# Hybrid encoder step: ScalarE alone empties the attention output bank, the mix moves, the next rows are turned in seven banks, evictions lag a slot

## The edit

- **Output bank of attention A.** ScalarE copies both halves (`finish`), behind the slot's sigmoids and one slot earlier than `finish_lo` was called; GpSimd adds them a slot later (`finish_add`). The next head's first mix waits for ScalarE's copies (`o_out`) alone. SyncE's store of the head is called a slot later. There is one buffer for the sum instead of two.
- **Output bank of attention B.** The same: `o_copy` copies both halves and goes ahead of `exps`, `o_add` moves to GpSimd, the mix waits for the copies (`wo_out`).
- **Order in the sweep.** `pe_slot` issues the mix ahead of the projection tiles. On VectorE and GpSimd the evictions and weight splits come one slot later, behind the attention's work of that slot; ScalarE's stay. The first slot's scores go behind its projection tiles.
- **Order in the window stage.** The chunk is cut in three parts: four tiles, scores, one tile (`MIX_TILE` = 5), the mix, three tiles. In the last group: first piece, scores, two tiles of the second, the mix, six tiles. The turn of the WV chunk moves from the end of slot 2 to slot 3, behind the scores. VectorE makes the low parts of the probabilities ahead of the gate eviction.
- **Next rows.** Six of the eight units are turned ahead of the last chunk, each in a bank of its own (`XBANK` names banks 3 to 7 and 2), and two behind it. `x_hi` waits until the last chunk's matmuls have read the tile that it overwrites (`x_read`). The sample's rows are scaled in slot 12 instead of 13 and turned in bank 5. `WSLOTS` is 15. The projection's first chunk waits for each tile's low part by the new count `x_done`.
- **Queues.** `load_first` is issued in slot 12 instead of at the end of the window stage.
- **Last stage.** `BEGIN` is 8 instead of 14; the last head's add goes to GpSimd.

The diff, cut:

```diff
-    def finish_lo(self, act, t):
-        e = t.h % 2
+    def finish(self, act, t):
         act.wait_ge(self.mixed, t.tile + 1)
-        if t.head >= 2:
-            act.wait_ge(self.o_stored[e], 16 * (t.head // 2))
-        act.activation(self.o_sum[e][HD:P, :], self.o_ps[HD:P, :], ACT.Copy).then_inc(self.o_lo_out, 1)
+        if t.head:
+            act.wait_ge(self.o_stored[(t.head - 1) % 2], 16 * ((t.head + 1) // 2))
+        act.activation(self.o_sum[0:HD, 0, :], self.o_ps[0:HD, :], ACT.Copy)
+        act.activation(self.o_sum[0:HD, 1, :], self.o_ps[HD:P, :], ACT.Copy).then_inc(self.o_out, 1)
...
-    def finish_add(self, dve, t):
-        e = t.h % 2
-        dve.wait_ge(self.o_lo_out, t.head + 1)
-        dve.tensor_tensor(self.o_sum[e][0:HD, :], self.o_ps[0:HD, :], self.o_sum[e][HD:P, :],
-                          ALU.add).then_inc(self.o_ready, 1)
+    def finish_add(self, pool, t):
+        pool.wait_ge(self.o_out, t.head + 1)
+        o = self.o_sum[0:HD]
+        pool.tensor_tensor(o[:, 0, :], o[:, 0, :], o[:, 1, :], ALU.add).then_inc(self.o_ready, 1)
...
-                pe.wait_ge(self.o_ready, t.head)
+                pe.wait_ge(self.o_out, t.head)
...
-        fill()
         if LEAD + LAG <= i:
             self.mix(pe, Tile(q, i - LEAD - LAG))
+        fill()
...
-        n = i - LEAD - LAG - 1
+        n = i - LEAD - LAG
...
     def act_slot(self, act, q, i):
         tiles = sweep_tiles(q)
-        if self.head_done(q, i):
-            self.finish_lo(act, self.head_done(q, i))
         if LEAD <= i < tiles + LEAD:
             self.back_hi(act, Tile(q, i - LEAD))
         if i < tiles:
             self.sigmoids(act, Tile(q, i))
+        if self.head_done(q, i):
+            self.finish(act, self.head_done(q, i))
     def dve_slot(self, dve, q, i):
...
-        if self.head_done(q, i):
-            self.finish_add(dve, self.head_done(q, i))
...
     def pool_slot(self, pool, q, i):
...
+        if self.head_done(q, i - 1):
+            self.finish_add(pool, self.head_done(q, i - 1))
...
+XBANK = [3, 4, 5, 6, 7, 2, 3, 4]
+XAHEAD = 6
...
-WSLOTS = NW + 2
+WSLOTS = NW + 1
 SCORE_AT, TURN_AT, MIX_AT = 3, 4, 5
+MIX_TILE = 5
...
-                        done = att.head_done(g - 1, i - 1)
+                        done = att.head_done(g - 1, i - 2)
...
-                    if w == WSLOTS and g < LASTG:
+                    if w == 12 and g < LASTG:
                         att.load_first(sp, g)
...
+            def o_add(ws):
+                pool.wait_ge(wo_out, ws + 1)
+                o = o_win[ws % 2]
+                pool.tensor_tensor(o[:, 0, :], o[:, 0, :], o[:, 1, :], ALU.add).then_inc(wo_ready, 1)
...
-                    pool.wait_ge(unit_ready, XLAST[g] + 1)
-                for i in range(beside(g) + 1):
+                    pool.wait_ge(x_turned, DT * (g + 1))
+                for i in range(beside(g) + 1 + (g > 0)):
                     if g:
                         att.pool_slot(pool, g - 1, i)
-                    for u in evac_units(g, i):
+                    for u in evac_units(g, i - (g > 0)):
                         if u.ends:
                             split_lo(C0 + u.c + 2)
+                if g:
+                    att.finish_add(pool, att.last_tile(g - 1))
...
+                    if window_step(w, MIX_AT) is not None:
+                        o_add(WSTEPS * g + window_step(w, MIX_AT))
...
+                act.wait_ge(x_turned, DT * g + dt + 1)
+                if g and dt < DT - 1:
+                    act.wait_ge(x_read, (DT - 1) * (g - 1) + dt + 1)
+                elif g:
+                    act.wait_ge(unit_ready, chunk_units(g - 1, NC - 1)[-1].n + 1)
+                act.activation(XH[:, dt, 0:SB], ps[XBANK[dt]][:], ACT.Copy, scale=gcol[:, dt:dt + 1])\
+                   .then_inc(x_hi_ready, 1)
...
-                act.activation(o_win[ws % 2][HD:P, :], o_ps[HD:P, :], ACT.Copy).then_inc(wo_lo, 1)
+                act.activation(o_win[ws % 2][:, 0, :], o_ps[0:HD, :], ACT.Copy)
+                act.activation(o_win[ws % 2][:, 1, :], o_ps[HD:P, :], ACT.Copy).then_inc(wo_out, 1)
...
+                    if window_step(w, MIX_AT) is not None:
+                        o_copy(WSTEPS * g + window_step(w, MIX_AT))
+                    if window_step(w, SCORE_AT) is not None:
+                        exps(WSTEPS * g + window_step(w, SCORE_AT))
...
-                    if window_step(w, SCORE_AT) is not None:
-                        exps(WSTEPS * g + window_step(w, SCORE_AT))
-                    if window_step(w, MIX_AT) is not None:
-                        o_copy(WSTEPS * g + window_step(w, MIX_AT))
...
+                    if w == NW - 1 and g + 1 < NSB:
+                        for dt in range(DT - 2):
+                            x_hi(g + 1, dt)
+                    if w == NW and g + 1 < NSB:
+                        for dt in range(DT - 2, DT):
                             x_hi(g + 1, dt)
...
-                for i in range(beside(g) + 1):
+                for i in range(beside(g) + 1 + (g > 0)):
                     if g:
                         att.dve_slot(dve, g - 1, i)
-                    for u in evac_units(g, i):
+                    for u in evac_units(g, i - (g > 0)):
                         evac(u)
                 if g:
-                    att.finish_add(dve, att.last_tile(g - 1))
...
-                    if 11 <= w < 11 + PAIRS:
-                        evac(chunk_units(g, NA + w - 1)[-1])
                     st = window_step(w, MIX_AT)
                     if st is not None:
                         for slot in range(2):
                             pt_lo_copy(WSTEPS * g + st, slot)
+                    if 11 <= w < 11 + PAIRS:
+                        evac(chunk_units(g, NA + w - 1)[-1])
...
-                    if window_step(w, MIX_AT) is not None:
-                        o_add(WSTEPS * g + window_step(w, MIX_AT))
...
-                u = XUNIT[g, dt]
-                ring_free(u)
                 pe.wait_ge(scaled, QB * (g + 1))
+                if dt >= XAHEAD:
+                    pe.wait_ge(x_done, DT * g + dt - XAHEAD + 1)
                 for j in range(QB):
-                    last = pe.transpose(ring[u.n % 2][:, j * P:(j + 1) * P], x[:, j, dt * P:(dt + 1) * P], s.ident[:])
-                last.then_inc(unit_ready, 1)
+                    last = pe.transpose(ps[XBANK[dt]][:, j * P:(j + 1) * P], x[:, j, dt * P:(dt + 1) * P], s.ident[:])
+                last.then_inc(x_turned, 1)
...
-                    if g:
+                    if g and i:
                         att.pe_slot(pe, g - 1, i, lambda: fill(i))
                     else:
                         fill(i)
+                    if g and i == 0:
+                        pe.wait_ge(x_done, DT * (g + 1))
+                        if g == LASTG:
+                            pe.wait_ge(x_done, DT * NSB + 1)
+                        att.pe_slot(pe, g - 1, 0, lambda: None)
...
-                for w in range(WSLOTS):
+                for w in range(NW):
                     if w == 0:
                         sums_q(g)
-                    units = chunk_units(g, NA + w) if w < NW else []
-                    if units:
-                        project(units[0], range(DT if g == LASTG else DT // 2))
-                    if w == 2:
-                        turn_back(g)
-                    if window_step(w, SCORE_AT) is not None:
-                        take_scores(g, window_step(w, SCORE_AT))
-                    if window_step(w, MIX_AT) is not None:
-                        if w == MIX_AT and g:
-                            pe.wait_ge(att.o_ready, HEADS * g)
-                        window_mix(g, window_step(w, MIX_AT))
-                    if units:
-                        project(units[-1], range(0 if g == LASTG else DT // 2, DT))
+                    if w == NW - 1 and g + 1 < NSB:
+                        pe.wait_ge(shifted, WSTEPS * (g + 1))
+                        pe.wait_ge(pt_lo_ready, 2 * WSTEPS * (g + 1))
+                        pe.wait_ge(wo_out, WSTEPS * (g + 1))
+                        pe.wait_ge(rows_ready, 10 * (g + 1))
+                        pe.wait_ge(v_hi_ready, 5 * (g + 1))
+                        for dt in range(XAHEAD):
+                            turn_x(g + 1, dt)
+                    pieces = chunk_units(g, NA + w)
+                    if len(pieces) == 1:
+                        parts = [(pieces[0], 0, DT // 2), (pieces[0], DT // 2, MIX_TILE), (pieces[0], MIX_TILE, DT)]
+                    else:
+                        parts = [(pieces[0], 0, DT), (pieces[1], 0, 2), (pieces[1], 2, DT)]
+                    for n, (u, a, b) in enumerate(parts):
+                        project(u, range(a, b))
+                        if n == 0 and w == 2:
+                            turn_back(g)
+                        if n == 0 and window_step(w, SCORE_AT) is not None:
+                            take_scores(g, window_step(w, SCORE_AT))
```

(20 more changed lines are left out.)

129 lines of the change are left out of this document (55 added, 74 removed).

## The program it belongs to

```python
# A: stick_breaking
z = einsum('bqhd,bkhd->bhqk', q, k) * HEAD_DIM ** -0.5
log_keep = where(mask, log_sigmoid(-z), 0.0)
after = cumsum(log_keep, axis=3, reverse=True) - log_keep
w = where(mask, exp(log_sigmoid(z) + after), 0.0)
out = einsum('bhqk,bkhd->bqhd', w, v)
# B: sink_attention, keys normalized, band of 192
s = einsum(q, k) * HEAD_DIM ** -0.5 - slopes * dist     # masked outside the band
m = maximum(max(s), sink);  p = exp(s - m)
p = p / (sum(p) + exp(sink - m));  out = einsum(p, v)
# combine
mixed = concatenate([sb_o * silu(sb_gate), win_o * silu(win_gate)])
y = x + mixed @ w_out
```

## Where the time went without the edit

| | |
|---|---|
| median of 3 runs | 1626.64 us |
| the profiled execution | 1627.97 us |
| its span, mean granted clock of TensorE | 1626.2 us, 0.937 |
| start, first projection | 0 to 101 us |
| window stages g = 0, 1, 2, 3 | 101 to 229.8, 344.5 to 475, 647 to 775.9, 1010 to 1156 |
| turns of the next rows | 229.8 to 241.8, 475 to 488.5, 775.9 to 788.2 |
| sweeps 0, 1, 2 beside projections | 241.8 to 344.5, 488.5 to 647, 788.2 to 1010 |
| sample stage | 1156 to 1214 |
| last sweep with output projection, tail | 1214 to 1557.7, to 1626.2 |

### Profiler output for the unedited kernel

How to read it: one execution, slowest core, us unless ns; L and a number is a source line. 1 busy time by engine, 2 the same in 40 slices (tenths; PEclk the granted TensorE clock), 3 DMA queues, 4 the chain that set the end, 5 groups by cost and what they waited for, 6 DMA issues and landing times. The chain is left out here.

```text
span 1626.2 us, 22624 instructions
## 1 busy us (share of the span) xinstructions
PE 1421.3 (87%) x7657; PEld 1192.8 (73%) x7657; DVE 954.4 (59%) x1517; ACT 889.6 (55%) x1886; POOL 753.9 (46%) x529
## 2 busy tenths in 40 slices
PE   4998979998978999898898999888633999999979
PEld 3887758887757788776787888888522788888857
DVE  3205745625746776276688886266232888888821
ACT  3426546636546776465587776354214666666610
POOL 1453425554425565443455565433516665455511
PEclk9999989999988999999899999999855999999999
DMA  3453554643554362354533432244216555555253
GB/s 103 127 171 107 155 155 144 194 152 107 148 155 129 112 196 81 130 156 140 152 112 105 152 117 75 61 139 124 84 36 204 149 152 158 172 150 155 88 127 109
DMA packets 236283, 214.77 MB, mean 132 GB/s; under 512 B 16256, under 2 KB 180680, under 8 KB 236168
## 3 DMA queue, kind: packets, MB, share of 16 engines
q1 hardware_dynamic: 236168, 213.32, 43.9%
HBM read 153.86 MB, written 59.51 MB: 131 GB/s over the span
## 5 line engine op out<-in xcount | busy, mean ns | idle before, releaser
L176 POOL TENSOR_TENSOR c_weight<-c_take,c_kept 128x512 f32<-128x512 f32 (+2 forms) x320 | 332.3, 1059 | 298.0 <-PE z_ps L254 111.8
L609 POOL TENSOR_TENSOR w_lo<-w_raw,w_hi 128x1024 fp32r<-128x1024 f32 x104 | 252.2, 2425 | 348.1 <-ACT w_hi L706 347.9
L1092 PE MATMUL ps<-XH,w_hi 128*128 128x512 f32 (+2 forms) x1040 | 389.2, 374 | 14.1 <-issue 9.5
L1093 PE MATMUL ps<-XL,w_hi 128*128 128x512 f32 (+2 forms) x1040 | 377.4, 363 | 0.0
L1094 PE MATMUL ps<-XH,w_lo 128*128 128x512 f32 (+2 forms) x1040 | 377.0, 362 | 0.0
L1092 PEld LDWEIGHTS ps<-XH,w_hi 128*128 128x128 f32 x1040 | 205.2, 197 | 44.8 <-issue 16.3
L1094 PEld LDWEIGHTS ps<-XH,w_lo 128*128 128x128 f32 x1040 | 204.2, 196 | 28.6
L1093 PEld LDWEIGHTS ps<-XL,w_hi 128*128 128x128 f32 x1040 | 205.3, 197 | 27.0
L706 ACT ACTIVATE w_hi<-w_raw 128x1024 fp32r<-128x1024 f32 x104 | 110.0, 1057 | 93.7 <-PE ps L1094 92.2
L194 ACT ACTIVATE c_w<-ps 128x512 fp32r<-128x512 f32 x192 | 100.1, 521 | 102.5 <-PE ps L254 101.7
L813 ACT ACTIVATE c_kept<-c_kept,b_shift 128x256 f32<-128x256 f32 x128 | 63.6, 498 | 130.2 <-DVE b_sink_in L976 130.2
(11 more groups left out here) (247 smaller groups left out, 2828.4 us busy)
## 6 DMA issues: line engine op xcount, KB each, us to landing
w_raw<-in_w_in SPq DMA_DIRECT2D x104, 512.0 KB, 4.1
c_k<-k_parts SPq DMA_DIRECT2D x80, 256.0 KB, 3.5
c_v<-v_parts SPq DMA_DIRECT2D x80, 256.0 KB, 2.9
c_weight<-in_x_prompt SPq DMA_DIRECT2D x16, 512.0 KB, 6.0
gateT<-sa SPq DMA_DIRECT2D x32, 256.0 KB, 4.4
v_parts<-rv SPq DMA_DIRECT2D x16, 512.0 KB, 3.7
c_q_hi<-q_parts SPq DMA_DIRECT2D x64, 128.0 KB, 3.5
c_q_lo<-q_parts SPq DMA_DIRECT2D x64, 128.0 KB, 3.5
```

The lines of the kernel that those rows point to most:

```text
L176: pool.tensor_tensor(self.weight[:, t.step % 2, t.j, 0:n], self.take[:, t.j, 0:n], self.kept[:, t.j, t.base + 1:t.base + n + 1], ALU.mult) ...
L609: pool.tensor_tensor(w_lo[C % 2][:], w_raw[C % 2][:], f32(w_hi[C % 2][:]), ALU.subtract)\
L1092: pe.matmul(out, w_hi[C % 2][:, dt, :], xh, start=(dt == 0), stop=False)
L1093: pe.matmul(out, w_hi[C % 2][:, dt, :], xl, start=False, stop=False)
```

## Measured

Change in run time: -4.7%.

The changed kernel takes 1548.05 us, the median of four runs (1546.99 to 1550.92), against 1625.45 for the kernel before in the same session: a ratio of 0.953, 95% interval 0.951 to 0.955, 77.4 us less. Forecast were 1522, with 1495 to 1560 as the range.

The account below looks back on a forecast made before the run. PE, busy 87% of the span, was taken as the bound, so only fewer PE waits help. The terms sum to 104.7 us off 1627.97, giving 1523.3, or 1522 as median; range 1495 to 1560, the forecast's own 1505 to 1540.

Parts of the forecast that it names:

- signs of being right: Mix waits at most 1 us; slots 8.9; WV turn under 0.5; first score under 7; L266 under 8; end 9 to 10.
- Window stages 0 to 2: Groups 0 to 2: waits for low parts and low keys go, with half-clock stretches; 13.9 a stage, -41.7 us.
- rival (e): Waits stay under other names because another release comes last at the same place; half the terms, 1575 us; chance 0.06.
- Rival (c), the port: 32 window adds on GpSimd each blocked for a VectorE multiplication, on PE's path: 39 us, 1561 us; chance 0.03.
- Turns of the next rows: Last window chunk to sweeps' first scores: shorter turns and waits gain 18.9, clock 5.6; together -24.5 us.
- Sweeps: Output-bank waits gain 9.7, lagging evictions 5.3, four half-clock stretches 6.8; mix ahead of projection costs nothing: -21.8 us.
- Group 3: Its window stage: output copy goes ahead, 8 x 0.6, plus 4.5 for the keys' wait and clock: -9.3 us.
- Start: First rows' eight turns: with seven banks instead of two, four waits of some 0.8 go: -3.3 us.
- Last sweep and end: Last sweep: products from slot 8 fill PE's waits, -5.0 us; end: second copy and GpSimd's add, +0.9 us.
- Rival (a): Window slots: VectorE's and ScalarE's loop becomes the slot, mix waits 0.45 again; 14 us less gain, 1536; 0.24 with (b).
- Rival (b): Clock stays at 0.50 in sweeps' first slots and behind a wait kept per window stage; 14 us, 1536; 0.24 with (a).
- Rivals (d): Sweeps: banks emptied a slot later stop PE's unit after next; slower than before, 1731 us; chance 0.03.

Follow-up runs that it names:

- c_copylate: `b2_adddve` with ScalarE's two copies of the window's output bank behind the exponentials instead of ahead: 1543.5 us.
- c_evacfirst: `b2_adddve` with VectorE's gate eviction ahead of the low parts again: 1525.3 us.
- c_tile4: `b2_adddve` with MIX_TILE = 4, the mix directly behind the scores as before: 1514.8 us.
- b2_adddve: Changed kernel with load_first in window slot 13, projection tiles ahead of the sweeps' mix, and the window's add on VectorE instead of GpSimd: 1514.3 us.
- e_loads: Changed kernel with load_first issued in window slot 13, behind that slot's weight load, instead of slot 12: 1527.3 us.
- e_mixlate: Changed kernel with the projection tiles ahead of the mix again in the sweeps: 1541.8 us.
- e_nolag: Changed kernel with VectorE's evictions and GpSimd's weight splits back in their old slot: 1553.3 us.
- e_begin14: Changed kernel with BEGIN = 14 as before: 1553.6 us.
- b2_rows: Changed kernel with load_first in slot 13, projection tiles ahead of the sweeps' mix, and VectorE's rows copy ahead of scores and maximum: 1551.1 us.

## Review

### Why the prediction came out as it did

The direction and the range held; the forecast was 26 us too low, just above the 1505 to 1540 of its own case. By the table the profiles fall 24 us short of the sum: 12.3 in the turns, 5.1 in the sample stage, 4.7 in the sweeps with their clock, 4.1 in group 3, 3.6 in the window stages, 1.6 at the end, less 4.0 and 3.5 at the start and in the last sweep, which came out better than said. Of its signs of being right three came (no mix waiting over 1 us, nothing at the WV turn, 9.79 at the end) and three did not (slots of 8.9, under 8 us at L266, the clock at 1.00 soon after the first scores). Point by point:

- **Window stages 0 to 2: right within 3.6 us, with one release missed.** The mix's waits are gone (7.6 a stage said), the key wait fell from 3.4 to 0.5 by the gap between matmuls, two of three half-clock stretches a stage are gone. `c_copylate` shows that the copies' place carried it, as the step said; `c_evacfirst` the longest wait; `c_tile4` that the tile, counted as 0.7 of the 2.0 us of cover, was not needed. What the step left out is the wait of a chunk's turn for VectorE's copy of the rows, 3.6 us in seven slots of a stage where two slots had 1.7 before (rival (e) had named it as an example, without a price): the GpSimd add had been priced by its own 1.1 (it takes 1.28) and as "only a store waits for it".
- **Rival (c), the port: right in kind, wrong in who waits.** It had GpSimd's add blocked by VectorE's multiplication. The add blocks VectorE's smallest operations, in three slots the multiplication, and through them PE. Its price, 6.6 us of the median in `b2_adddve`, was far below the 39 us of the rival: an operation is held by 1.0 us at most, the 27 together by 20 us, and much of that meets time to spare.
- **Turns of the next rows: the step that failed.** Of 18.9 us 6.6 came. The working of the copies was right to 0.1 us, as `e_loads` shows; "weight loads due two chunks later, priced at nothing" was not. The bound written beside it, 3 us three times, was too small: the waits were longer by 4.7, 4.6 and 3.7 us. These 13.0 are half of the 26 us, and the 5.6 us of clock didn't come either; with the load put back 2.5 of them do.
- **Sweeps: the sum nearly right, its parts not.** That the sum fits is luck. The bank gave 5.0 of the 9.7 counted (14.2 us of waits became 9.2). "That the mix goes ahead of the projection costs nothing" is wrong by 6.3 us (`e_mixlate`); the step counted the two sigmoids beside PE's work, but not that their order against the mix changes. The wait for the head's store is a second one left out. Against these, six half-clock stretches went instead of four, 10.2 us for 6.8, and the waits for VectorE fell by 6.5 (10.7 to 4.2) where 5.3 was counted for the lag; `e_nolag` bears out the kind, and by its median the size.
- **Group 3: -5.2, not -9.3.** Even slots lost 0.64 us, as the step said (10.74 to 10.10). Odd slots grew by 0.4 (11.0 to 11.36), since the 1.0 us of the port lies in their loop, and one of them was 12.88, with PE at half clock from 1025.9 to 1029.3.
- **Start: -7.3, not -3.3.** The step counted the idle time of four waits, 0.8 each. From one pair of turns to the next it was 2.70 to 2.85 us before and is 1.44 now (5.76 for 32 transposes): a wait cost 1.3 us where its idle time was 0.8. Another 2.1 us went in the first projection.
- **Last sweep and end: near.** -8.5 in the profile, and 5.6 by the median of `e_begin14`, against 5.0. The wait at the end grew from 8.58 to 9.79, by 1.2 where 0.9 was said.
- **Rival (a)** lies just behind: `b2_rows` added 0.7 us to its loop and lost 30 us. **Rival (b)** held for the sweeps' starts in the changed kernel. **Rivals (d) and (e)** didn't occur, but for the part of (e) that the load and the port made.
